# Layer-norm sums of a two-layer hybrid decoder step: seven of eight tiles pre-added on GpSimd, and the history stores issued in the last down projection

**Trace summary.** The page is one execution under the profiler, slowest core; times in us unless marked ns, Lnnn a source line. Parts: engine busy times, 40 slices in busy tenths (PEclk is TensorE's granted clock), DMA queues, the critical chain, the costliest instruction groups (busy, mean ns, idle before and its releaser), DMA issues.

```text
span 581.4 us, 10772 instructions; the slowest of 8 cores (578.2 to 581.4 us)
## 1 busy us (share of the span) xinstructions
PE 562.6 (97%) x4318; PEld 545.8 (94%) x4318; DVE 353.5 (61%) x700; ACT 284.8 (49%) x605; POOL 82.7 (14%) x114
## 2 busy tenths in 40 slices
PE   4999999999999999999999999999999999999993
PEld 4999999999667999999999999999999999999993
DVE  0065974537621322599888857566427998885764
ACT  1135122135524663468777754420034987885632
POOL 4008885056300001000000000000000000000000
PEclk9888999999999999899999999998889999999998
DMA  8897202015610073557878867688785677775721
GB/s 251 249 328 204 70 8 76 2 26 141 194 53 1 2 218 95 193 191 255 271 254 270 269 207 246 224 253 257 224 282 192 242 276 274 268 279 210 263 100 39
DMA packets 17938, 108.38 MB, mean 186 GB/s; under 512 B 2716, under 2 KB 4108, under 8 KB 5728
## 3 DMA queue, kind: packets, MB, share of 16 engines
q1 hardware_dynamic: 16576, 104.60, 54.8%
q0 software_dynamic: 1312, 3.09, 2.0%
HBM read 106.19 MB, written 1.50 MB: 185 GB/s over the span
## 4 chain that ended last, share of the span: by engine, by line
PE 89%; DVE 5%; DMA 3%; ACT 1%; issue 0%; SPq 0%
PE PS L606 30%; PE PS L591 16%; PE PS L607 12%; PE PS L618 6%; PE PS L619 6%; PE PS L620 6%; PE PS L783 4%; PE PS L771 3%; DMA RINGW<-in_w_stream 3%; PE PS L831 1%; PE PS L833 1%; DVE Z L1378 1%; DVE MX L1267 1%; PE PS L775 1%; PE PS L743 1%; PE PS L803 1%
## 5 line engine op out<-in xcount | busy, mean ns | idle before, releaser
L1116 DVE TENSOR_TENSOR RINGL<-RINGW,WHI 128x1024 fp32r<-128x1024 f32 x124 | 149.8, 1222 | 43.1 <-ACT WHI L1024 43.1
L606 PE MATMUL PS<-X,WHI 128*128 128x302 f32 (+1 forms) x640 | 158.4, 340 | 0.3
L607 PE MATMUL PS<-X,RINGL 128*128 128x152 f32 (+1 forms) x640 | 147.9, 231 | 0.0
L1024 ACT CAST WHI<-RINGW 128x1024 fp32r<-128x1024 f32 x124 | 127.6, 1045 | 1.9 <-DMA RINGW<-in_w_stream 1.9
L607 PEld LDWEIGHTS PS<-X,RINGL 128*128 128x128 f32 x640 | 123.2, 192 | 0.0
L606 PEld LDWEIGHTS PS<-X,WHI 128*128 128x128 f32 x640 | 121.2, 189 | 1.6 <-DVE X L1370 1.3
L606 PE MATMUL PS<-H,WHI 128*128 128x302 f32 (+1 forms) x352 | 87.9, 340 | 0.0
L607 PE MATMUL PS<-H,RINGL 128*128 128x152 f32 (+1 forms) x352 | 81.3, 231 | 0.0
L607 PEld LDWEIGHTS PS<-H,RINGL 128*128 128x128 f32 x352 | 67.3, 191 | 0.0
L606 PEld LDWEIGHTS PS<-H,WHI 128*128 128x128 f32 x352 | 66.4, 189 | 0.0
L563 POOL TENSOR_TENSOR Z<-Z,STAT 128x604 f32<-128x604 f32 (+1 forms) x4 | 5.2, 1301 | 313.4 <-ACT STAT L1051 313.4
(11 more groups left out here) (254 smaller groups left out, 1073.6 us busy)
## 6 DMA issues: line engine op xcount, KB each, us to landing
RINGW<-in_w_stream SPq DMA_DIRECT2D x88, 1024.0 KB, 6.6
XCARAW<-in_x_keys SPq DMA_DIRECT2D x2, 1064.0 KB, 9.4
XCBRAW<-in_x_keys SPq DMA_DIRECT2D x2, 1064.0 KB, 8.3
WKRAW<-in_w_k SPq DMA_DIRECT2D x2, 1024.0 KB, 16.4
WVRAW<-in_w_v SPq DMA_DIRECT2D x1, 1040.0 KB, 10.6
WVRAW<-in_w_v SPq DMA_DIRECT2D x2, 520.0 KB, 12.1
RINGW<-in_w_stream SPq DMA_DIRECT2D x2, 512.0 KB, 7.6
CST<-in_consts SPq DMA_DIRECT2D x1, 1019.5 KB, 12.8
```

What stands on the lines that cost most here:

```text
L606: pe.matmul(PS[:, g % 4, 0:2 * n], WHI[:, no % HRING, i % HTL, :], x[:, k, 0:2 * n], start=k == 0, stop=False)
L607: m = pe.matmul(PS[:, g % 4, 0:n + n % 2], low_place(i // PT_)[:, i % PT_, :], x[:, k, 0:n + n % 2], start=False, stop=k == last)
L1024: act.copy(WHI[:, SPLIT_NO[hf] % HRING], raw_half(place, hf)).then_inc(w_hi, 1)
L1116: return dve.tensor_tensor(out, raw, hi.bitcast(F32), ALU.subtract)
```

**Timings so far.**

- median of 3 runs: 581.24 us
- profiled execution, its own time: 583.22 us
- span of its slowest core: 581.4 us
- cores, shortest to longest span: 578.2 to 581.4 us
- busy TensorE (matmul): 562.6 us, 97%
- busy VectorE / ScalarE / GpSimd: 353.5 / 284.8 / 82.7 us
- chain that ended last: PE 89%, DVE 5%, DMA 3%, ACT 1%

**Computes.**

```python
def layer_norm(x, g, b):
    mu = xf.mean(-1, keepdims=True)
    var = jnp.square(xf - mu).mean(-1, keepdims=True)
    return (xf - mu) * lax.rsqrt(var + LN_EPS) * g + b

def swiglu(x, wg, wu, wd):
    return (jax.nn.silu(x @ wg) * (x @ wu)) @ wd

for layer in range(2):
    # layer 0: convolution and attention; layer 1: short convolution (sconv) and causal pooling (pool)
    mix = mixer(x)                     # ends in a (1024 x 1024) output projection
    x = layer_norm(ALPHA * x + mix, ln_mix_g[layer], ln_mix_b[layer])
    x = layer_norm(ALPHA * x + swiglu(x, w_gate, w_up, w_down), ln_ffn_g[layer], ln_ffn_b[layer])
# outputs: y, the keys and values, and the last positions of sconv and pool inputs (histories)
```

**Change tried.** GpSimd adds up tiles 0 to 6 of Z, and of SQ, into a new tile SUMS as they come. TensorE then multiplies SUMS (two matmuls, `first_stats`, after all eight products) and tile 7 (two matmuls, `last_stats`): four for each norm where there were sixteen. The stores of the pool and sconv histories are issued once the second group of the last down projection is done, between GpSimd's work for norms 2 and 3.

```diff
--- before.py
+++ after.py
@@ -279,6 +279,7 @@
         DPL, o = at("DPL", o, [P, HT, N0])
         MIX1, o = at("MIX1", o, [P, KT, N1])
         TAP, o = at("TAP", o, [P, 2, YE])
+        SUMS, o = at("SUMS", o, [P, 2, N0])
         assert o <= z_at
 
         WHI, o = at("WHI", mixer_at, [P, HRING, HTL, P], F32R)
@@ -356,7 +357,7 @@
         sq_ready, stat_done, msq_ready, var_step, var_ready, sd_ready, rs_ready, cen_ready, nrm_ready, x_ready = (
             sem("sq_ready"), sem("stat_done"), sem("msq_ready"), sem("var_step"), sem("var_ready"), sem("sd_ready"), sem("rs_ready"),
             sem("cen_ready"), sem("nrm_ready"), [sem("x_act"), sem("x_dve")])
-        pool_cen = sem("pool_cen")
+        pool_cen, sum_step = sem("pool_cen"), sem("sum_step")
         gz_ready, mean_ready, fold_step, fold_ready = sem("gz_ready"), sem("mean_ready"), sem("fold_step"), sem("fold_ready")
         silu_ready, h_ready = sem("silu_ready"), sem("h_ready")
         pext_ready = sem("pext_ready")
@@ -402,6 +403,11 @@
 
 
         BEHIND = (G_GU0, G_PD, G_GU1)
+
+
+        def summed_up(l, part, o):
+
+            return 2 * (KT - 2) * l + 2 * (o - 1) + part + 1
 
         def x_made(l, o):
 
@@ -562,16 +568,36 @@
                 gp.wait_ge(mean_ready, l + 1)
                 gp.tensor_tensor(z, z, STAT[:, 3, 0:n].unsqueeze(1).to_broadcast([P, HT, n]), ALU.subtract).then_inc(pool_cen, 1)
 
+            def sums(l):
+
+                g, n = NORMS[l]
+                if l:
+                    gp.wait_ge(stat_done, l)
+                for o in range(1, KT - 1):
+                    gp.wait_ge(taken, g + o + 1)
+                    if o > 1:
+                        gp.wait_ge(sum_step, summed_up(l, 0, o - 1))
+                    gp.tensor_tensor(SUMS[:, 0, 0:n], SUMS[:, 0, 0:n] if o > 1 else Z[:, 0, 0:n], Z[:, o, 0:n], ALU.add).then_inc(sum_step, 1)
+                    gp.wait_ge(sq_ready, KT * l + o + 1)
+                    if o > 1:
+                        gp.wait_ge(sum_step, summed_up(l, 1, o - 1))
+                    gp.tensor_tensor(SUMS[:, 1, 0:n], SUMS[:, 1, 0:n] if o > 1 else SQ[:, 0, 0:n], SQ[:, o, 0:n], ALU.add).then_inc(sum_step, 1)
+
+            sums(0)
             centre(0)
+            sums(1)
             centre(1)
+            sums(2)
+            centre(2)
+
+            gp.wait_ge(acc_done, G_DN1 + 2)
             gp.wait_ge(pext_ready, NFOLD)
-            gp.wait_ge(taken, G_PD + 4)
             gp.wait_ge(phist_in, 16)
             gp.dma_start(t["pool"], PEXT[:, :, OWN:PE_]).then_inc(stored, 16)
             gp.wait_ge(y_ready, 2 * HT)
             gp.wait_ge(yhist_in, 16)
             gp.dma_start(t["sconv"], YEXT[:, :, OWN:YE]).then_inc(stored, 16)
-            centre(2)
+            sums(3)
             centre(3)
 
         @block.tensor
@@ -824,30 +850,34 @@
                 if n >= 3:
                     values(n - 3)
 
-            def stats(l, o):
+            def first_stats(l):
+
+                n = NORMS[l][1]
+                for part in range(2):
+                    pe.wait_ge(sum_step, summed_up(l, part, KT - 2))
+                    pe.matmul(PS[:, 4 + part, 0:n], ONES_D, SUMS[:, part, 0:n], start=True, stop=False)
+
+            def last_stats(l):
 
                 g, n = NORMS[l]
-                pe.wait_ge(taken, g + o + 1)
-                pe.matmul(PS[:, 4, 0:n], ONES_D, Z[:, o, 0:n], start=o == 0, stop=o == KT - 1)
-                pe.wait_ge(sq_ready, KT * l + o + 1)
-                m = pe.matmul(PS[:, 5, 0:n], ONES_D, SQ[:, o, 0:n], start=o == 0, stop=o == KT - 1)
-                if o == KT - 1:
-                    m.then_inc(stat_done, 1)
+                pe.wait_ge(taken, g + KT)
+                pe.matmul(PS[:, 4, 0:n], ONES_D, Z[:, KT - 1, 0:n], start=False, stop=True)
+                pe.wait_ge(sq_ready, KT * (l + 1))
+                pe.matmul(PS[:, 5, 0:n], ONES_D, SQ[:, KT - 1, 0:n], start=False, stop=True).then_inc(stat_done, 1)
 
             def summed(l, x, need=None):
                 g, n = NORMS[l]
                 for o in range(KT):
                     (split_product if l % 2 else product)(g + o, x, n, need if o == 0 else None)
-                    if o >= 1:
-                        stats(l, o - 1)
+                first_stats(l)
                 if l == len(BEHIND):
-                    stats(l, KT - 1)
+                    last_stats(l)
                     return
 
                 def gained(k):
                     pe.wait_ge(gz_ready, KT * l + k + 1)
                     if k == KT - 3:
-                        stats(l, KT - 1)
+                        last_stats(l)
 
                 for i in range(NFOLD):
                     product(BEHIND[l] + i, lambda k: GZ[:, k, 0:n + 2], n + 2, gained if i == 0 else None)
```

**Forecast.** TensorE, busy 97% of the span, was taken to bound the kernel. Norms 1, 3, 0 and 2 summed as 3.0 + 2.7 + 1.8 - 0.4 = 7.1 us, stores 0, so 574.1 us, range 571.0 to 577.6.

**Effect.** The edit saved 1.2% of the run time.

The changed kernel takes 0.9881 of the time of the kernel before (95% interval 0.9847 to 0.9916), 6.9 us less of 580.7 us. The median over all its executions, 585.36 us against 580.71 us, is no measure of it: in five of its eight some cores were granted a lower clock for long stretches, one of eight of before took 637.28 us, and the ratio leaves these out.

A forecast was written before the change was run, and what follows sets the result against it.

The forecast's parts named there:

- Norm 1, forecast 3.0 us: At norm 1, six pairs of sum matmuls leave TensorE's stream at 0.50 us each: 3.0 us gained.
- Norm 3, forecast 2.7 us: At norm 3, with 136 columns for 151, six pairs at an estimated 0.45 us each: 2.7 us gained.
- Norm 0, forecast 1.8 us: At norm 0, six pairs cost about 3.4 us; half counted, as tile 6 waits for VectorE: 1.8 us gained.
- Norm 2, forecast 0.4 us lost: At norm 2, the six pairs, 2.8 us, become waiting, and GpSimd's add comes before the sums: 0.4 us lost.
- The history stores, forecast 0: The moved history stores are small and go to a stretch with slack: 0.
- a lower clock over the down projections: Over two down projections, clock 0.87 instead of 1.00 adds 13 us, giving 587 us; chance of slower 0.03.

**Why the forecast of the time was right and two of its terms were not.**

The forecast was 574.1 us, 7.1 us faster; measured were 6.9 us (ratio 0.9881). Norms 1 and 3 stand behind the two down projections, norms 0 and 2 behind the mixers' output projections. The main cause is the matmul time taken out of TensorE's stream behind the two down projections: with the pre-adds at norms 1 and 3 alone the kernel took 0.9895 of the time of before, 6.1 us less. The rest of the sum came out right by luck, as two misjudged terms cancelled: moving the stores gave some 3 us that were forecast as zero, and the pre-adds at norms 0 and 2 took some 2 us or more where 1.4 us of gain were forecast.

**Norm 1, forecast 3.0 us: right.** The forecast counted six pairs of matmuls of 0.50 us. From norm 0 to norm 1 every core of every kernel traced in the experiments took 138.4 us with sixteen matmuls and 135.4 us with four (unrounded 138.44 and 135.36), 3.1 us less. GpSimd's sums were ready 3 us before TensorE came to them.

**Norm 3, forecast 2.7 us: right.** The fastest cores took 130.1 us with sixteen matmuls and 127.3 us with four, 2.8 us less.

**Norm 0, forecast 1.8 us: too much.** The forecast expected that VectorE, held by two weight splits, would form tile 6 late, and that TensorE would wait for GpSimd's sum. It does: 2.05 us for the values and 0.21 us for the squares. At full clock the stage fell from 21.3 to 20.3 us, 1.0 us, but on three of eight cores only. The forecast left out the clock behind that wait. On these three cores the next ten matmul instructions took 1.47 us, on the other five 2.01 to 2.69 us, and the stage took 21.3 to 22.8 us there, as much as before or more.

**Norm 2, forecast 0.4 us lost: right direction, too small.** With the stores moved, the stage from norm 1 to norm 2 took 51.9 us on most cores with sixteen matmuls and 53.4 to 54.5 us with four: 1.5 to 2.6 us lost. The forecast turned six pairs into waiting and added GpSimd's 0.47 us. It left out what the pause does to TensorE. Having stood still for 3.5 us, it had a granted clock of 0.66 in the 3 us after (0.50, that is 1.2 GHz for 2.4, on core 1 of another trace of the change, where the wait was 3.94 us), and ten matmul instructions that end in 1.34 us at full clock took 1.89 to 2.51 us. With sixteen matmuls TensorE's work filled the same 3.5 us, and the clock stayed at 1.00. The matmuls that were saved here had cost nothing, since the early splits (weights that ScalarE and VectorE split for the next part while the projection runs) set the end of the stage, and they kept the engine active. The Trainium skill, "TensorE: Matmul & The Clock Gate" (Why this matters for your kernels), advises against longer idle gaps between bursts of matmuls, as the clock drops behind them; the trace agrees, with 0.50 to 0.66 granted behind the gap. Two readings in the forecast of this norm were off, without a price: the load of the first early split is issued when the first output group ends, at 421.01 us, and not the second, and three rounds of split and tile, not four, lead from 430.42 to 439.68 us.

**The history stores, forecast 0: wrong.** The forecast called them small and looked at where they go, a stretch with slack. The step that failed is that it put at nothing what they cost where they stood. The bytes are few (76 KB and 24 KB), but with the stores between norms 1 and 2 the weight stream behind them slowed: in 6 us, DMA moved 0.83 MB against 1.72 MB with the stores moved, though the weight queue showed as busy as ever (91.5% against 87.4%). It was a dip and not a lower rate of the stage (337 GB/s in the 4 us from 404 us, 104 in the next 4, 371 in those from 420 us), but it came ahead of the weights that all waited for. The load of the first early split took 10.58 us to land, against 7.3 us with only the stores moved, and that split began 43.7 us after norm 1 against 40.4; ScalarE, VectorE and TensorE waited for it in turn. With only the stores moved, the kernel took 0.9944 of the time of before (0.9909 to 0.9979), 3.2 us less, and the stage 51.9 us on most cores where it took 54.5 to 56.6 us with them in place with the clock at 1.00 in both up to the weights' landing. The trace before held the sign: a pool and a sconv store issued inside the stage, and a chain whose longest DMA piece was the load behind them (the store from the timeline of core 1, the load from the chain of waits):

```profile
415.77 0.73 POOL L573 DMA_DIRECT2D out_sconv<-YEXT  x1 [19.65 <-DVE YEXT L1466]
...
421.01 9.39 DMA RINGW<-in_w_stream
```

That load was taken as fixed in the forecast; it was its landing time that moved. Issued in the last down projection the stores cost nothing that shows (130.1 us from norm 2 to norm 3 on the quickest cores, as before), although they land there in 12.3 and 14.9 us.

Why so few bytes slow the stream so much was not tried, nor were the two stores moved one at a time. By their shapes the stores write pieces of 152 and 48 bytes. The Trainium skill, "DMA: Bandwidth & Descriptors" (the table at its head), puts line rate at 512 bytes and more, with a read-modify-write below. That this is the reason is not shown, as no run here changed the size of the pieces alone.

**The rivals.** That a higher granted clock between norms 1 and 2 was the gain is ruled out: with pre-adds at norms 0 and 2 only, this clock was 1.00 on every core up to the wait and the kernel gained nothing (1.0001), and the kernel before, in the executions that count beside the changed one, was granted 0.980 to 0.996 on each core over the whole execution against 0.978 to 0.992. That a lower clock over the down projections would turn the gain into a loss was not seen: from norm 0 to norm 1 all cores took 135.4 us. Between norms 2 and 3 single cores lost up to 4.5 us in the change (132.0 against 127.5 us), but also 5 us in the kernel with pre-adds at norms 1 and 3 only and the stores moved (132.4 against 127.3 us), which has no pauses at norms 0 and 2, so the pauses are not shown to be the cause of that. Both slow cores were granted 0.79 from 432 to 448 us, where a quick one of each kernel had 1.00.

The account, in us: norms 1 and 3 give 3.1 and 2.8, the stores 3.2. These three sum to 9.1, and the kernel with just these three parts measured 9.2 less. The pre-adds of norms 0 and 2 take back 2.3 of it, which leaves 6.9. The fit is closer than the measurements allow: the ratios come from different chips, and their intervals reach some 2 us and more to each side. On one chip, with the stores moved and the adds of norms 0 and 2 made in both, sixteen matmuls at every norm gave 0.9899 and four at norms 0 and 2 gave 1.0001, a cost of 5.9 us. So the sign of the last term is shown, and its size only as 2 to 6 us. How it is shared between norm 0 and norm 2 varies from core to core and is not settled.

**What to carry to other kernels.**

Taking work from the busiest engine pays only where that engine ends the stage. Where another chain ends it, the work was filling a gap for free, and the gap that opens can cost the clock as well: here sixteen matmuls at norms 0 and 2 and four at norms 1 and 3 measured best (0.9842, against 0.9881 with four at every norm). Judge a small store by the transfer that runs beside it and by who waits for that one, not by its bytes. And when a forecast meets its total, check its terms one by one: this one was right to 0.2 us with two terms wrong by some 3 us and more in opposite directions.

**What the runs showed of the hardware that was not expected.**

- With a store of 24 KB in flight for most of 6 us (issued at 404.5 us and landed 8.0 us later, window 408 to 414 us), the DMA traffic of a core was 139 GB/s, against 287 GB/s in the same stretch without it, and the weight queue was shown as over 85% busy in both.
- A wait of 3.5 to 4 us brought TensorE's clock to half: core 1 of the kernel with pre-adds at norms 0 and 2 shows 0.98 from 420 to 424 us and 0.50 from 424 to 428 us, the window in which its wait of 3.6 us ended. Behind shorter waits it went either way. At norm 0 of the change, waits of 2.05 and 2.06 us were followed by ten matmul instructions in 1.47 us on three cores, as at full clock, and in 2.01 to 2.69 us on four. At norm 2 of the kernel with pre-adds at norms 1 and 3 and the stores in place, a wait of 2.07 us was followed by sixteen in 3.67 us, for 2.02 at full clock.
- GpSimd adds 136 columns in 0.42 to 0.47 us late in the stage, beside VectorE's splits, which kept their 1.23 us.
